# Latent-attention heads in pairs, their 64-row products in the two row halves of the array, and gate tiles between their steps

## The edit

The squares of the heads are summed with the two rotary halves as two 64-row products into two banks, next to each other, where before each was a 128-row product with a half-zero matrix. Scores are made for two heads (four scores) at a time: four 128-row products, then four 64-row products that alternate between rows 0 to 63 and rows 64 to 127. Gate tile 0 goes ahead of the stick-breaking values, tiles 1, 2 and 3 go between the steps of the two pairs of heads, and the branch products begin with the stick-breaking half. ScalarE takes the sigmoid of tiles 0 and 1 in one later instruction, and reads tiles 2 and 3 after the heads. VectorE does a modulation share after each pair of heads.

```diff
@@ -92,21 +92,12 @@
     return []
 
 
-def plan_heads(n, scores, turn, value, early=(), before=(), after=()):
-
-
-    out = list(scores(0)) + list(scores(1)) + list(early)
-    for h in range(n):
-        out += list(before if h == n - 1 else ()) + turn(h) + list(after if h == n - 1 else ())
-        if h + 2 < n:
-            out += scores(h + 2)
-        out += value(h)
-    return out
-
-
 def mla_heads():
-    return plan_heads(H1, lambda h: [("s", 2 * h), ("s", 2 * h + 1)], lambda h: [("turn", h)],
-                      lambda h: [("mla_v", h)], early=[("gates", 0)], before=[("gates", 1)])
+    def two(job, h):
+        return [(job, h), (job, h + 1)]
+
+    return [("s", i) for i in range(4)] + [("gates", 1)] + two("turn", 0) + [("s", i) for i in range(4, 8)] + \
+        two("mla_v", 0) + [("gates", 2)] + two("turn", 2) + [("gates", 3)] + two("mla_v", 2)
 
 
 NORMED = each("kk", 2) + each("qa", 4) + each("qb", 4)
@@ -198,9 +189,9 @@
 
         out = [("ss1", 0)] + each("lat", 4) + each("qsb", 4) + [("sslat", 0)] + each("ksb", 4) + each("z", 4)
         out += each("q", 6) + each("k", 4) + each("vmla", 2) + each("ssq", 2) + each("ssk", 2) + each("vsb", 2)
-        out += each("cum", 4) + [("swap", 0), ("swap", 1)] + each("sb_v", 4)
+        out += each("cum", 4) + [("swap", 0), ("swap", 1), ("gates", 0)] + each("sb_v", 4)
         out += mla_heads()
-        out += [("br", 0), ("br", 1)] + [x for t in range(2, KT) for x in (("gates", t), ("br", t))]
+        out += each("br", 4) + [x for t in range(4, KT) for x in (("gates", t), ("br", t))]
         out += each("out", KT) + [("ss2", 0), ("up", 0), ("upv", 0)] + each("up", FT)[1:]
         out += [("ssx", 0)] * (phase == "b1") + each("down", KT)
     elif phase in ("d0", "d1"):
@@ -861,9 +852,15 @@
                 def head_squares(job, s0, rope):
 
                     for m in range(2):
-                        bank = R.bank(job, m)
-                        product(job, m, [(bank[:, j * T:(j + 1) * T], [(ones, sq[:, s0 + 2 * m + j]), (const_of("rowhalf", j, P), sq[:, rope[m]])])
-                                         for j in range(2)])
+                        pe.wait_ge(*R.free(job, m))
+                    for j in range(2):
+
+                        at = slice(j * T, (j + 1) * T)
+                        for m in range(2):
+                            mm(R.bank(job, m)[:, at], ones, sq[:, s0 + 2 * j + m], True, False)
+                        for m in range(2):
+                            side = slice(64 * m, 64 * m + 64)
+                            mm(R.bank(job, m)[:, at], ones[side], sq[side, rope[j]], False, True, R.filled(job, m) if j else None)
 
                 pe.wait_ge(*R.evac("q", 5))
                 head_squares("ssq", 0, (4, 5))
@@ -886,15 +883,6 @@
                 for n, (scaled, f) in enumerate(((q_scaled, qf), (k_scaled, kf))):
                     pe.wait_ge(*scaled.take())
                     product("swap", n, [(R.bank("swap", n)[:, :].rearrange("p (a b) -> p a b", a=2), [(swap32, f[:, 4:6])])])
-                for i in range(H1):
-                    pe.wait_ge(*sb_ready.take())
-                    bank = R.bank("sb_v", i)
-                    if i == 0:
-                        pe.wait_ge(*R.evac("vsb", 1))
-                    pe.wait_ge(*R.free("sb_v", i))
-                    v0, v1 = (X[:, 2 * t + i // 2, T + (i % 2) * P:T + (i % 2) * P + P] for t in range(2))
-                    mm(bank[:, 0:T], v0, sp[:, i, 0:T], True, False)
-                    mm(bank[:, P:T], v1, sp[:, i, T:384], False, True, R.filled("sb_v", i))
                 def both_gates(t):
                     cm, cs = R.chunk("gm", t // 4), R.chunk("gs", t // 4)
                     if t % 4 == 0:
@@ -906,19 +894,40 @@
                     if t % 4 == 3:
                         used.extend((cm, cs))
 
+                both_gates(0)
+                for i in range(H1):
+                    pe.wait_ge(*sb_ready.take())
+                    bank = R.bank("sb_v", i)
+                    if i == 0:
+                        pe.wait_ge(*R.evac("vsb", 1))
+                    pe.wait_ge(*R.free("sb_v", i))
+                    v0, v1 = (X[:, 2 * t + i // 2, T + (i % 2) * P:T + (i % 2) * P + P] for t in range(2))
+                    mm(bank[:, 0:T], v0, sp[:, i, 0:T], True, False)
+                    mm(bank[:, P:T], v1, sp[:, i, T:384], False, True, R.filled("sb_v", i))
+
+                def two_scores(i0):
+
+                    for i in range(i0, i0 + 4):
+                        hd, qt = divmod(i, 2)
+                        n = (qt + 1) * P
+                        pe.wait_ge(*R.free("s", i))
+                        mm(R.bank("s", i)[:, 0:n], qf[:, hd, qt * P:(qt + 1) * P], kf[:, hd, 0:n], True, False)
+                    for i in (i0, i0 + 2, i0 + 1, i0 + 3):
+                        hd, qt = divmod(i, 2)
+                        n = (qt + 1) * P
+                        side = slice(64 * (hd % 2), 64 * (hd % 2) + 64)
+                        mm(R.bank("s", i)[:, 0:n], qf[side, 4 + hd // 2, qt * P:(qt + 1) * P], kf[side, 4 + hd // 2, 0:n], False, True,
+                           R.filled("s", i))
+
                 for job, i in mla_heads():
                     if job == "gates":
                         both_gates(i)
                     elif job == "s":
-                        hd, qt = divmod(i, 2)
-                        n = (qt + 1) * P
                         if i == 0:
                             pe.wait_ge(*q_ready.take())
                             pe.wait_ge(*k_ready.take())
-                        r0 = 64 * (hd % 2)
-                        product("s", i, [(R.bank("s", i)[:, 0:n], [
-                            (qf[:, hd, qt * P:(qt + 1) * P], kf[:, hd, 0:n]),
-                            (qf[r0:r0 + 64, 4 + hd // 2, qt * P:(qt + 1) * P], kf[r0:r0 + 64, 4 + hd // 2, 0:n])])])
+                        if i % 4 == 0:
+                            two_scores(i)
                     elif job == "turn":
                         pe.wait_ge(*probs_normed.take(2))
                         bank, a, b = R.bank("turn", i), sc1[:, 2 * i % 4], sc1[:, (2 * i + 1) % 4]
@@ -933,15 +942,19 @@
                 pe.wait_ge(*R.evac("sb_v", H1 - 1))
                 wm, ws = R.chunk("wm"), R.chunk("ws")
                 for t in range(KT):
-                    if t >= 2:
+                    if t >= 4:
                         both_gates(t)
                     if t == 0:
                         pe.wait_ge(*R.loaded(wm))
                         pe.wait_ge(*R.loaded(ws))
+                    bank = R.bank("br", t)
+                    pe.wait_ge(*R.free("br", t))
+                    for k in range(4):
+                        mm(bank[:, T:2 * T], tile_of(ws, k, t, 1024), ysb[:, k], k == 0, k == 3)
+                    if t == 0:
                         pe.wait_ge(*R.evac("mla_v", H1 - 1))
-                    bank = R.bank("br", t)
-                    product("br", t, [(bank[:, n * T:(n + 1) * T], [(tile_of(c, k, t, 1024), y[:, k]) for k in range(4)])
-                                      for n, (c, y) in enumerate(((wm, ymla), (ws, ysb)))])
+                    for k in range(4):
+                        mm(bank[:, 0:T], tile_of(wm, k, t, 1024), ymla[:, k], k == 0, k == 3, R.filled("br", t) if k == 3 else None)
                 used.extend((wm, ws))
                 out_product(merged1, T)
                 c = R.chunk("up", 0)
@@ -1476,24 +1489,28 @@
                 for i in range(H1):
                     act.wait_ge(*R.evac("cum", i))
                     A(sp[:, i], zm[:, i], ACT.Exp).then_inc(*sb_ready.inc())
-                for i in range(H1):
-                    act.wait_ge(*R.full("sb_v", i))
-                    A(ysb[:, i], R.bank("sb_v", i)[:, 0:T], ACT.Copy).then_inc(*R.freed("sb_v", i))
                 def both_gates(t):
                     act.wait_ge(*R.full("gates", t))
                     if t >= 2:
                         act.wait_ge(*R.evac("br", t - 2))
-                    bank, func = R.bank("gates", t), ACT.Sigmoid if t else ACT.Identity
+                    bank, func = R.bank("gates", t), ACT.Sigmoid if t >= 2 else ACT.Identity
                     A(sig1[:, t % 2, 0:T], bank[:, 0:T], func, bias=q1(L, "b_gm", t))
                     A(sig1[:, t % 2, T:512], bank[:, T:512], func, bias=q1(L, "b_gs", t)).then_inc(*R.freed("gates", t))
 
+                act.wait_ge(*sb_ready.take(H1))
+                both_gates(0)
+                for i in range(H1):
+                    act.wait_ge(*R.full("sb_v", i))
+                    A(ysb[:, i], R.bank("sb_v", i)[:, 0:T], ACT.Copy).then_inc(*R.freed("sb_v", i))
                 for job, i in mla_heads():
                     if job == "gates":
                         if i == 1:
+                            both_gates(i)
+                        elif i == 2:
                             sigmoids()
                             act.wait_ge(*R.evac("gates", 0))
```

(26 more changed lines are left out.)

## What the kernel has to compute

```python
# first block, per layer l of 2 (SEQ 256, D 1024; float32 throughout)
h = rms_norm(x, g_norm1[l]) * (1.0 + sc1) + sh1
u = h @ w_in[l] + b_in[l]
q_lat, kv_lat, k_rope, q_sb, k_sb, v_sb, gate_mla, gate_sb = jnp.split(u, IN_SPLIT_POINTS, axis=-1)
...
k = jnp.concatenate([k_nope, k_rope_h], axis=-1)      # 4 heads of 128 + 64
q = rms_norm(q, g_q_head[l])                          # over all 192
k = rms_norm(k, g_k_head[l])
q = jnp.concatenate([q[..., :QK_NOPE_DIM], rope(q[..., QK_NOPE_DIM:], positions)], axis=-1)
k = jnp.concatenate([k[..., :QK_NOPE_DIM], rope(k[..., QK_NOPE_DIM:], positions)], axis=-1)
y_mla = causal_softmax_attention(q, k, v_mla)
y_sb = stick_breaking_attention(...)                  # 4 heads of 128
merged = (jax.nn.sigmoid(gate_mla) * (y_mla @ w_branch_mla[l])
          + jax.nn.sigmoid(gate_sb) * (y_sb @ w_branch_sb[l]))
x = x + gt1 * (merged @ w_out[l])
h = rms_norm(x, g_norm2[l]) * (1.0 + sc2) + sh2
up = causal_depthwise_conv(h @ w_up[l], w_conv[l], b_conv[l])
...
x = x + gt2 * ((jax.nn.silu(a) * v_ff) @ w_down[l])
# second block: two layers of three-branch mixing and 16 experts, on x and a context
```

## Where the time went without the edit

| | |
|---|---|
| time of three runs | 2771.05, 2773.86, 2774.17 us; median 2773.86 us |
| the profiled execution | span 2769.5 us (its own time: first to last instruction), 31704 instructions |
| TensorE matmul busy | 2485.1 us, 90% |
| VectorE, ScalarE busy | 1028.2 us (37%), 551.5 us (20%) |
| mean granted TensorE clock | 0.963 of full speed |
| chain that ended last | PE 72%, DMA 22%, DVE 4%, ACT 2% |
| the heads of the two layers | about 120 to 160 us and 568 to 606 us from the start |

### Profiler output for the unedited kernel

One profiled execution on the slowest core, in us unless ns is written; L12 is line 12 of the kernel. 1 busy time (PEld: TensorE's weight loads), 2 busy tenths in 40 slices (PEclk: granted clock), 3 DMA queues, 4 the chain that ended last, 5 costly groups with the idle time before them and its releaser, 6 DMA issues.

```text
span 2769.5 us, 31704 instructions
## 1 busy us (share of the span) xinstructions
PE 2485.1 (90%) x12974; PEld 1651.5 (60%) x12974; DVE 1028.2 (37%) x2211; ACT 551.5 (20%) x1252; POOL 18.7 (1%) x35
## 2 busy tenths in 40 slices
PE   7999999999999999999998997988899998656565
PEld 5688888868888744555564342432467886323232
DVE  6723550551663255555773120220255443101010
ACT  2412120321211254310011111111354001000000
POOL 0000000000000000000000000000000000000000
PEclk9999999999999999999999999999999999878888
DMA  9535564623755310123535899999822649999997
GB/s 394 226 122 204 221 260 165 273 91 138 280 224 205 118 61 31 61 113 135 211 137 224 328 427 428 427 427 428 356 102 92 259 180 417 427 428 427 427 428 321
DMA packets 54201, 708.07 MB, mean 256 GB/s; under 512 B 5857, under 2 KB 7905, under 8 KB 11441
## 3 DMA queue, kind: packets, MB, share of 16 engines
q1 hardware_dynamic: 49906, 686.61, 60.6%
q0 software_dynamic: 4160, 19.51, 1.9%
HBM read 705.05 MB, written 1.05 MB: 255 GB/s over the span
## 4 chain that ended last, share of the span: by engine, by line
PE 72%; DMA 22%; DVE 4%; ACT 2%; issue 1%; SPq 0%; DVEq 0%; ACTq 0%
PE bank L758 70%; DMA ring<-weights 21%; PE bank L757 1%; DMA X<-x_cols 1%; DVE work L1771 0%; DVE work L1770 0%; DVE ring L1745 0%; DVE work L1875 0%; ACT work L1428 0%; ACT work L1426 0%; ACT work L1427 0%; DVE work L1876 0%; ACT work L1678 0%; ACT work L1557 0%; DVE work L1765 0%
## 5 line engine op out<-in xcount | busy, mean ns | idle before, releaser
L758 PE MATMUL bank<-h,ring 128*128 128x256 f32 (+1 forms) x3664 | 929.5, 413 | 11.1 <-ACT h L1434 9.9
L758 PEld LDWEIGHTS bank<-h,ring 128*128 128x128 f32 x3664 | 697.1, 191 | 232.8 <-issue 150.1
L758 PE MATMUL bank<-ring,work 128*32 128x256 f32 (+1 forms) x4400 | 562.0, 513 | 209.4 <-DMA ring<-weights 205.0
L758 PEld LDWEIGHTS bank<-ring,work 128*32 128x32 f32 (+1 forms) x4400 | 211.5, 132 | 535.6 <-issue 305.3
L758 PE MATMUL bank<-work,ring 128*128 128x256 f32 (+2 forms) x1904 | 494.1, 417 | 2.7 <-ACT work L1507 1.3
L758 PEld LDWEIGHTS bank<-work,ring 128*128 128x128 f32 x1904 | 361.0, 190 | 115.5 <-issue 74.1
L758 PE MATMUL bank<-work 128*128 128x128 f32 (+6 forms) x1416 | 252.5, 390 | 24.0 <-ACT work L1586 5.3
L2278 DVE TENSOR_TENSOR work<-bank,work 128x512 f32<-128x512 f32 (+1 forms) x32 | 17.9, 558 | 596.1 <-ACT work L1668 596.1
L1745 DVE SCALAR_TENSOR_TENSOR ring<-ring,crow 128x1024 f32<-128x1024 f32 x192 | 229.1, 1220 | 19.5 <-DMA ring<-weights 18.7
L758 PEld LDWEIGHTS bank<-work 128*128 128x128 f32 (+3 forms) x1416 | 170.0, 180 | 93.1 <-issue 40.7
L1798 DVE SCALAR_TENSOR_TENSOR X<-bank,mod,X 128x256 f32<-128x256 f32 x136 | 61.2, 481 | 227.3 <-PE bank L758 226.6
(11 more groups left out here) (219 smaller groups left out, 1374.3 us busy)
## 6 DMA issues: line engine op xcount, KB each, us to landing
ring<-weights SPq DMA_DIRECT2D x322, 2048.0 KB, 19.8
ring<-weights SPq DMA_DIRECT2D x8, 1024.0 KB, 12.6
work<-held POOLq DMA_DIRECT2D x4, 768.0 KB, 11.5
h<-held POOLq DMA_DIRECT2D x1, 2048.0 KB, 8.3
h<-held POOLq DMA_DIRECT2D x2, 1024.0 KB, 7.7
work<-held POOLq DMA_DIRECT2D x6, 256.0 KB, 14.4
cst<-held POOLq DMA_DIRECT2D x2, 768.0 KB, 24.1
work<-held POOLq DMA_DIRECT2D x1, 1280.0 KB, 16.1
```

Of the source, the lines that this page charges most:

```text
L758: nc.tensor.matmul(o, l, r, start=start, stop=stop)
```

## On the chip

Run time went down by 1.1%.

The changed kernel takes 2740.35 us (median of four runs, 2738.67 to 2741.93); beside it the kernel before took 2772.6 us (four runs). The ratio is 0.9886, with a 95% interval from 0.9873 to 0.99: faster by 32 us.

What follows compares the result with a forecast made beforehand. TensorE was taken to set the time around the heads. Waits 5.9, clock 5.1 and products 2.7 us made 13.7 us a layer, 27 us for two; less a 3 us cut, this gave 2750 us, range 2744 to 2762.

Steps and rivals of the forecast that it cites:

- 5.9 us of waiting: First layer, TensorE: 0.91 us before the stick-breaking exponentials plus 4.98 us idle over the heads; nearly all expected back.
- 5.1 us of lower clock: First layer's heads: granted clock 0.82 over 28.5 us, so 10.3 us at the lower level; most of the cost expected back.
- the products, put at 2.7 us a layer: Squares and scores on TensorE: 64-row instructions in two row halves overlap incompletely; 1.35 us from squares, about as much from scores.
- 62% of a 128-row one: TensorE instructions of 512 columns: 0.272 us for 64 rows, 0.438 us for 128, making 16 square instructions 38% cheaper.
- 3 us taken off for a wait that stays or a clock that still falls: General cut of 3 us from the 27 us gain of both layers, for a wait or clock fall left somewhere.
- the tiles, put at 11.0 us a layer: Gate tiles moved in front of TensorE's waits around the heads: 5.9 us of waiting plus 5.1 us of clock per layer.
- VectorE's softmax of four scores ends inside one gate tile: Heads: VectorE needs about as long for four scores as one gate tile, 7 us, lasts, so tiles 1 to 3 cover it.
- The second layer gains what the first does: Second layer taken as alike to the first: 13.7 us a layer makes 27 us for both.
- The forecast's opening: Where the change acts, TensorE sets the time: busy almost without a gap around the heads, the chain of waits over it.
- The feared other side: Heads: 64-row products run serially, clock falls again, first four-score softmax outlasts its tile; 2781 us; chance of slower 0.03.

## Review

### Why the prediction was right in its mechanism and too small in its size

**The main cause: gate tiles cover TensorE's waits, and with the waits the falls of its clock go.** The forecast said that the tiles would bring back 5.9 us of waiting and most of 5.1 us of lower clock in each of the two layers. With the new order alone, and squares and scores written as before, the kernel took 0.9908 of the time before (2748.95 us, no idle time over the heads, clock 1.00), against 0.9886 for the whole change. Between marks in the traces that the change leaves alone, one ahead of the squares of the heads and one far behind the heads, this order brought 11.85 us in the first layer and 12.09 us in the second, of 15.45 and 15.70 us in all: three quarters. The waits of the first layer went from 0.91 + 2.07 + 1.26 + 0.98 + 0.67 = 5.9 us to nothing, and 10.2 us at the lower level went too. What such a fall costs was seen with gate tile 0 back behind the first scores and the old squares and scores: of two layers with the same waits and products one spent 10.3 us at the lower level and the other none, and the one took 8.22 - 3.48 = 4.7 us more. The forecast's 5.1 us, half of the time at the lower level, is near that. The remaining 1.2 us the forecast had no term for: a wait costs more than its idle time. With gate tile 0 alone put back, the second layer lost 3.79 us, at a clock of 1.00, for two waits of 3.28 us in all, 0.25 us more for each; at that price five waits make 1.3 us, an estimate. Which part of the new order brings what was run only for gate tile 0.

**That the waits cause the falls is shown in one direction only.** Four kernels have no wait over the heads: the changed one, the one with the new order alone, and two that order the 64-row products otherwise (one of these waits 0.29 us ahead of the heads). In both layers of each the clock stayed at 1.00, eight times of eight, with the old single scores too. With gate tile 0 put back behind the first scores, waits of 1.21 and 2.07 us returned in both layers; the clock fell for 3.4 us in the first and not in the second. With the old products as well it fell for 10.3 us in the first and again not in the second. In the kernel before it fell in both. So in these runs the clock fell over the heads only where a wait had gone before, but whether a fall follows a wait, and how long a one, was not settled, and some 5 us a layer are no fixed price of these waits.

**The step that failed first: the products, put at 2.7 us a layer, half for the squares and half for the scores.** They brought 3.6 us, all of it on the scores. Four scores went from 4.08 to 2.26 us, 1.82 us, twice a layer. The squares went from 6.90 to 6.67 us, and the two groups behind them took 0.25 us more, so they brought nothing. The forecast took a 64-row instruction at 62% of a 128-row one from a mean over the whole run (0.272 against 0.438 us, 512 columns), read it as an incomplete overlap, and counted instructions. The mean hid two things that work against each other. Products in the two row halves overlap nearly in full: their instructions start 6 to 13 ns apart. And each change between 128 and 64 rows costs about 0.20 us: grouping the squares by row count, with four changes fewer, took them from 6.67 to 5.88 us. Both could have been read from the trace of the kernel before: in the second block's first group of eight 64-row instructions of 512 columns, from 993.93 us, two start 6 to 7 ns apart each time; inside the group a pair follows the last after 0.42 us, but it is 0.53 us behind the first pair and 0.52 us from the last pair to the next 128-row instruction. Single scores change eight times in four scores, grouped ones twice: 6 x 0.20 = 1.2 us, and the overlap gives the other 0.6 us. The new squares change eight times where they never changed: 1.6 us, which takes back the overlap of 8 x 0.216 = 1.7 us (eight pairs of instructions of 256 columns, 0.216 us each). The Trainium skill states, TensorEngine Tiling (Array Packing), section Key Properties: changing the tiling mode drains the engine, and different tiles load and multiply in parallel. The trace agrees with the second by the 6 to 13 ns, and with the first in that a change costs time, 0.20 us; that the engine drains meanwhile no run here shows.

**The step that failed second: 3 us taken off for a wait that stays or a clock that still falls.** Neither was there: TensorE was busy for 46.00 of 46.00 and 48.00 of 48.00 us over the heads, at clock 1.00. The sum of the forecast without this cut, 2773.86 - 27.4 = 2746.5 us, lies in the range. The two layers gained 15.45 + 15.70 = 31.15 us where the forecast had 24.4 us: of the 6.8 us between them, 3 us are this cut, 1.8 us the products and 1.9 us the tiles, put at 11.0 us a layer and measured at 11.85 and 12.09 us. That comes to 2742.7 us; the rest, down to 2740.35 us, is as small as the spread of the runs. The range's lower end of 2744 us left 2.5 us for all terms to be larger than estimated, and they were 3.7 us larger.

**What held.** VectorE's softmax of four scores ends inside one gate tile: the scores' maximum starts at 131.08 us and the last scaling ends at 136.61 us, while the tile lasts to 138.43 us. The second layer gains what the first does (15.70 us and 15.45 us), as the forecast took it to; that its clock had been at the lower level for as long, 10.2 us, was partly luck, since there it fell twice, for 6.8 us behind the wait for the rotated keys (2.08 us) and for 3.4 us behind the later ones. The forecast's opening, that the chain of waits runs over TensorE there, is right only within the heads: ahead of them, from about 100 to 120 us, it ran over VectorE's and ScalarE's work, which ends in the first two waits. And nothing later gave the time back: from the second block's first scores to the end it took 1775.57 us before and 1775.70 us after. The feared other side, 64-row products one after another and a clock that falls again, did not come; its 2781 us was worked out from no row.

### What to carry to other kernels

Independent tiles of work belong in front of the waits of a dependent chain, at least as long as the wait; in this kernel, where TensorE stopped waiting, the lower clock behind the waits went too, and that was nearly as much again as the waits, though such a wait was not always followed by it. Products of fewer rows should be grouped, all 128-row ones and then all 64-row ones, before it is asked how to pair them: a change of the row count cost 0.20 us, as much as the overlap of a pair of 256-column instructions gains. Before a mean over a whole run is used as the price of an instruction, the starts of single instructions should be read, since a mean holds what happens at the ends of groups too. And when all terms of a sum are estimated from rows, a general cut for something that may go wrong is a guess: it is better used to widen the range than to move the middle.

### What the runs showed of the hardware that was not expected

Two 64-row products in different halves overlap although they are not neighbours in the program: with both products of rows 0 to 63 ahead of both of rows 64 to 127, instructions of the two halves still start 13 ns apart, and four scores take 2.27 us as against 2.26 us. TensorE starts them out of the order of the program for that: the product of the second half starts 0.31 us before one of the first half that stands ahead of it. Equal work behind equal waits is not granted an equal clock: with gate tile 0 back behind the first scores, and squares and scores as before, both layers had a wait of 2.07 or 2.08 us and the same scores behind it, but the scores took 7.20 us in the first layer, with the clock at the lower level for 10.3 us, and 4.22 us in the second, at 1.00.
